# Weight sums of the seven-product feed-forward moved from GpSimd to VectorE, its hidden rows split in place, its residual scaled after the reload, down splits 1408 wide

**Profile.** One profiled execution on the slowest core, in us unless ns is written; L12 is line 12 of the kernel. 1 busy time (PEld: TensorE's weight loads), 2 busy tenths in 40 slices (PEclk: granted clock), 3 DMA queues, 4 the chain that ended last, 5 costly groups with the idle time before them and its releaser, 6 DMA issues.

```text
span 1846.1 us, 24446 instructions
## 1 busy us (share of the span) xinstructions
PE 1789.2 (97%) x9432; PEld 1493.3 (81%) x9432; DVE 1220.4 (66%) x1359; ACT 826.0 (45%) x1000; POOL 550.5 (30%) x551
## 2 busy tenths in 40 slices
PE   4999999999999999999899999999999999999998
PEld 3888888877888687887899998887888877888877
DVE  6556657566889997547888873368772467456452
ACT  3222223247566865326655552256232546234351
POOL 0411111041899641002655630041203921301000
PEclk8999999999999999999999999999999999999999
DMA  8466656464333233443323334365813332552411
GB/s 326 160 189 196 184 169 205 149 207 140 100 104 124 101 128 137 137 146 116 115 92 113 95 101 132 94 199 197 185 47 128 121 97 94 137 173 91 148 46 46
DMA packets 202616, 252.27 MB, mean 137 GB/s; under 512 B 6075, under 2 KB 180955, under 8 KB 200219
## 3 DMA queue, kind: packets, MB, share of 16 engines
q1 hardware_dynamic: 183595, 171.27, 29.0%
q0 software_dynamic: 13904, 55.62, 10.4%
q10 hardware_dynamic: 5024, 24.12, 3.5%
HBM read 229.49 MB, written 21.50 MB: 136 GB/s over the span
## 4 chain that ended last, share of the span: by engine, by line
PE 71%; POOL 8%; issue 8%; DVE 7%; ACT 3%; DMA 2%; SPq 1%; DVEq 0%; POOLq 0%; ACTq 0%
PE ps L2562 23%; PE ps L2761 12%; PE ps L2628 11%; POOL conv_out L548 6%; PE ps L2777 4%; PE ps L2592 3%; PE ps L3013 2%; PE ps L2959 2%; PE ps L3174 2%; PE ps L3092 2%; POOL squares_sum L529 2%; DVE w_lo L1448 1%; DMA w_raw<-in_ffn_w_gate 1%; PE ps L3024 1%; DVE b_lo L1625 1%
## 5 line engine op out<-in xcount | busy, mean ns | idle before, releaser
L1448 DVE TENSOR_TENSOR w_lo<-w_raw,w_hi 128x2048 fp32r<-128x2048 f32 x136 | 317.1, 2332 | 324.0 <-ACT w_hi L695 321.7
L695 ACT ACTIVATE w_hi<-w_raw 128x2048 fp32r<-128x2048 f32 x134 | 256.3, 1913 | 531.6 <-PE ps L2562 189.2
L2562 PE MATMUL ps<-u_hi,w_hi 128*128 128x512 f32 x656 | 257.9, 393 | 0.2 <-DVE w_lo L1448 0.2
L2562 PE MATMUL ps<-u_hi,w_lo 128*128 128x512 f32 x656 | 255.3, 389 | 0.0
L2562 PE MATMUL ps<-u_lo,w_hi 128*128 128x512 f32 x656 | 255.3, 389 | 0.0
L548 POOL TENSOR_TENSOR conv_out<-conv_out,conv_tap 128x512 f32<-128x512 f32 x106 | 168.8, 1592 | 65.2 <-ACT conv_tap L1002 50.5
L2562 PEld LDWEIGHTS ps<-u_hi,w_hi 128*128 128x128 f32 x656 | 123.2, 188 | 27.4 <-issue 1.3
L2562 PEld LDWEIGHTS ps<-u_lo,w_hi 128*128 128x128 f32 x656 | 123.2, 188 | 26.2 <-issue 1.0
L2562 PEld LDWEIGHTS ps<-u_hi,w_lo 128*128 128x128 f32 x656 | 123.2, 188 | 25.7
L2628 PE MATMUL ps<-hid_hi,w_hi 128*128 128x512 f32 x352 | 138.8, 394 | 0.7 <-DVE hid_lo L1597 0.7
L2628 PE MATMUL ps<-hid_hi,w_lo 128*128 128x512 f32 x352 | 137.1, 390 | 0.0
(11 more groups left out here) (600 smaller groups left out, 4279.8 us busy)
## 6 DMA issues: line engine op xcount, KB each, us to landing
w_raw<-in_w_in SPq DMA_DIRECT2D x44, 1024.0 KB, 5.2
ada_raw<-in_ada_w POOLq DMA_DIRECT2D x56, 512.0 KB, 4.9
w_raw<-in_ffn_w_gate SPq DMA_DIRECT2D x22, 1024.0 KB, 5.5
w_raw<-in_ffn_w_up SPq DMA_DIRECT2D x22, 1024.0 KB, 5.2
w_raw<-in_ffn_w_down SPq DMA_DIRECT2D x32, 704.0 KB, 4.6
ada_first<-in_ada_w SPq DMA_DIRECT2D x8, 1024.0 KB, 14.3
w_raw<-in_w_out SPq DMA_DIRECT2D x8, 1024.0 KB, 5.0
w_raw<-in_xa_wk SPq DMA_DIRECT2D x4, 1024.0 KB, 5.1
```

Of the source, the lines that this page charges most:

```text
L695: A(WHI[:, slot], WRAW[:, slot], ACT.Copy).then_inc(s["w_hi"], 1)
L1448: V.tensor_tensor(WLO[:, slot], WRAW[:, slot], WHI[:, slot].bitcast(F32), ALU.subtract).then_inc(s["w_lo"], 1)
L2562: ins = M(PS[:, 2 * j + t, 0:n], w[:, j, at_:at_ + P], a[:, k, 0:n], start=(k == 0 and q == 0), stop=(k == KT - 1 and q == 2))
```

**Timings so far.**

| | before |
|---|---|
| time, median of 3 runs | 1848.18 us |
| time of the profiled execution, its span | 1847.85 us, 1846.1 us |
| busy TensorE, its weight loads | 1789.2 us (97%), 1493.3 us (81%) |
| busy VectorE, ScalarE, GpSimd | 1220.4 (66%), 826.0 (45%), 550.5 us (30%) |
| granted TensorE clock, mean | 0.993 |
| TensorE's share of the chain that ended last | 71% |
| products of the 20 units, first to last start | 887.6 to 1104 us |

**Task.**

```python
def swiglu(u, w_gate, w_up, w_down):
    return (jax.nn.silu(u @ w_gate) * (u @ w_up)) @ w_down

def first_block(x, c, ...):
    ...
    x = layer_norm(DEEPNORM_ALPHA * x + (1 + g2[:, None, :]) * out, ln2_g, ln2_b)

    u = modulate(x, sh3, sc3)
    y = swiglu(u, ffn2_w_gate, ffn2_w_up, ffn2_w_down)
    x = layer_norm(DEEPNORM_ALPHA * x + FFN_RES_WEIGHT * (1 + g3[:, None, :]) * y, ln3_g, ln3_b)
    return x
```

**Patch.** VectorE makes the weight sums in three operations a unit (t1 and t3 in one of 1024 elements, then t2 and t4 of 512), two units' t1 and t3 in a ring; GpSimd makes none. The hidden rows of units 0 to 19 are made in the place of their low parts and split there, except the last pair. The store of the residual to DRAM no longer follows its scaling: it is stored unscaled, and ScalarE scales it after the reload, between the splits of the third and the fourth down chunk. Down chunks are split on 1408 of 2048 columns, those that they hold. The first unit's splits, and the place of the low part of B21 and B22 in VectorE's order, are changed.

```diff
-        TW12 = at("t1_t2", T0 + 8, [P, 2, 4, P])
-        TW34 = at("t3_t4", 44, [P, 2, 4, P])
+        T13 = at("t1_t3", T0 + 4, [P, 2, 2, 4, P])
+        T2F = at("t2", 44, [P, 4, P])
+        T4F = at("t4", 46, [P, 4, P])
+        HLF = at("hid_lo_f32", H0 + 44, [P, FT, L])
+        HF2 = at("hid_f32_last", T0 + 4, [P, 2, L])
+        hid_rows = lambda i: HLF[:, 2 * i:2 * i + 2] if i < 10 else HF2[:]
...
+        columns_used = lambda ph, i, j: CH if ph not in ("down1", "down2") or (isinstance(i, int) and i == 3 and j >= 2) else 11 * P
...
+        unit_out = lambda u: hid_rows(u // 2 + 1) if u % 2 else SIL[:]
...
-        HI_ORDER = [("s1", 0), ("b11", 0), ("t1", 0), ("t2", 0), ("s2", 0), ("s3", 0), ("s4", 0)]
-        LO_ORDER = [("s1", 0), ("b11", 0), ("t1", 0), ("t2", 0), ("s2", 0), ("s4", 0), ("s3", 0), ("t3", 0)]
+        HI_ORDER = [(x, 0) for x in ("s1", "b11", "t1", "s2", "s3", "t2", "s4", "t3")]
+        LO_ORDER = [(x, 0) for x in ("s1", "b11", "t1", "s2", "s3", "t2", "s4", "t3")]
         for u in range(UNITS):
             made = [("b11", u + 1), ("t1", u + 1), ("t4", u), ("t2", u + 1), ("t3", u + 1)]
-            HI_ORDER += made[:1] + [("t3", 0)] * (u == 0) + made[1:]
+            HI_ORDER += made
             LO_ORDER += made
...
-        raw_made = lambda n, u: (s["t_raw"], 4 * u + n)
+        raw_made = lambda what, u: (s["t_raw"], 3 * u + ("t13", "t2", "t4").index(what) + 1)
...
             pool.wait_ge(s["mm"], CB["mix"])
             ln_sum(2, X, lambda f: pair_tile("mix", f))
             ln_squares_sum(2, 2, 6)
-            pool.wait_ge(s["y_ready"], 16)
+            pool.wait_ge(s["ut_ready"], 24)
+            pool.wait_ge(s["uh_ready"], 24)
             pool.dma_start(x_dram, X[:]).then_inc(s["x_store"], 16)
-
-            for u in range(UNITS):
-                raw = unit_raw(u)
-                pool.wait_ge(*unit_load(u))
-                if u:
-                    pool.wait_ge(*lo_made("t1", u - 1))
-                    pool.wait_ge(*raw_made(2, u - 1))
-                else:
-                    pool.wait_ge(s["xn_ready"], 24)
-                nc.gpsimd.tensor_tensor(TW12[:, 0], raw[:, 0:4, P:2 * P], raw[:, 0:4, 0:P], ALU.subtract).then_inc(s["t_raw"], 1)
-                pool.wait_ge(*raw_made(1, u))
-                if u:
-                    pool.wait_ge(*lo_made("t2", u - 1))
-                    pool.wait_ge(*raw_made(4, u - 1))
-                nc.gpsimd.tensor_tensor(TW12[:, 1], raw[:, 4:8, P:2 * P], TW12[:, 0], ALU.subtract).then_inc(s["t_raw"], 1)
-                if u:
-                    pool.wait_ge(*lo_made("t3", u - 1))
-                else:
-                    pool.wait_ge(s["mm"], CB["ffn2"] + 2)
-                nc.gpsimd.tensor_tensor(TW34[:, 0], raw[:, 4:8, P:2 * P], raw[:, 0:4, P:2 * P], ALU.subtract).then_inc(s["t_raw"], 1)
-                pool.wait_ge(*raw_made(2, u))
-                if u:
-                    pool.wait_ge(*lo_made("t4", u - 1))
-                nc.gpsimd.tensor_tensor(TW34[:, 1], raw[:, 4:8, 0:P], TW12[:, 1], ALU.subtract).then_inc(s["t_raw"], 1)
             pool.wait_ge(s["mm"], CB["down2"])
             pool.wait_ge(s["x_store"], 16)
...
+            def residual_in(at_, f):
+                A(X[:, f], X[:, f], ACT.Identity, scale=LNX[:, at_, f:f + 1], bias=LNX[:, at_ + 1, f:f + 1]).then_inc(s["y_ready"], 1)
+
...
-                for f in range(KT):
-                    residual_in(f)
+                if ph == "wka":
+                    for f in range(KT):
+                        residual_in(at_, f)
...
@@ -860,23 +840,22 @@
                 A(SIL[:], PS[:, 0:2], ACT.Silu).then_inc(s["free0"], 1)
                 hi_b11(0)
                 hi_t1(0)
-                hi_t2(0)
                 act.wait_ge(s["x_store"], 16)
                 sum_hi(1, S2H[:])
                 sum_hi(2, S3H[:])
+                hi_t2(0)
+                act.wait_ge(s["mm"], CB["ffn2"] + 2)
+                sum_hi(3, UH[:, 0:4, HALF:L])
                 hi_b2(0)
+                hi_t3(0)
                 act.wait_ge(s["kv_store"], 64)
+                hidden_hi(0)
                 for u in range(UNITS):
                     v = u + 1
                     copy_p1(u)
-                    if u == 0:
-                        sum_hi(3, UH[:, 0:4, HALF:L])
                     if v < UNITS:
                         hi_b11(v)
                     copy_p5(u)
-                    if u == 0:
-                        hi_t3(0)
-                        hidden_hi(0)
                     if v < UNITS:
                         hi_t1(v)
                     hi_t4(u)
@@ -900,12 +879,6 @@
                 hidden_hi(10)
                 first_down_hi(1, unit_done(UNITS - 1))
 
-            def split_only(ph, m, its):
-                with act.Fori(0, its) as i:
-                    for j in range(m):
-                        hi_step(ph, i, m, j)
-
-
...
-                    split_only(ph, 4, 3)
+                    hi_step(ph, 0, 4, 0)
+                    act.wait_ge(s["x_reload"], 16)
+                    for f in range(KT):
+                        residual_in(4, f)
+                    for j in range(1, 4):
+                        hi_step(ph, 0, 4, j)
+                    with act.Fori(1, 3) as i:
+                        for j in range(4):
+                            hi_step(ph, i, 4, j)
                 hi_step(ph, 3, 4, 0)
...
-            def lo(slot, n):
+            def lo(slot, n, used):
 
                 dve.wait_ge(s["w_hi"], n + 1)
-                V.tensor_tensor(WLO[:, slot], WRAW[:, slot], WHI[:, slot].bitcast(F32), ALU.subtract).then_inc(s["w_lo"], 1)
+                V.tensor_tensor(WLO[:, slot, 0:used], WRAW[:, slot, 0:used], WHI[:, slot, 0:used].bitcast(F32), ALU.subtract).then_inc(s["w_lo"], 1)
 
             def lo_step(ph, i, m, j):
-                lo(j % 2, CB[ph] + m * i + (j + 2))
+                lo(j % 2, CB[ph] + m * i + (j + 2), columns_used(ph, i, j))
...
+            def make_t13(u):
+                dve.wait_ge(*unit_load(u))
+                if u >= 2:
+                    dve.wait_ge(*lo_made("t3", u - 2))
+                    dve.wait_ge(*raw_made("t2", u - 2))
+                raw = unit_raw(u)
+                V.tensor_tensor(T13[:, u % 2], raw[:, :, P:2 * P].rearrange("p (h k) n -> p h k n", h=2),
+                                raw[:, 0:4].rearrange("p k (h n) -> p h k n", h=2), ALU.subtract).then_inc(s["t_raw"], 1)
+
+            def make_t2(u):
+                dve.wait_ge(*raw_made("t13", u))
+                if u:
+                    dve.wait_ge(*raw_made("t4", u - 1))
+                    dve.wait_ge(*lo_made("t2", u - 1))
+                else:
+                    dve.wait_ge(s["mm"], CB["ffn2"] + 2)
+                V.tensor_tensor(T2F[:], unit_raw(u)[:, 4:8, P:2 * P], T13[:, u % 2, 0], ALU.subtract).then_inc(s["t_raw"], 1)
+
+            def make_t4(u):
+                dve.wait_ge(*raw_made("t2", u))
+                if u:
+                    dve.wait_ge(*lo_made("t4", u - 1))
+                V.tensor_tensor(T4F[:], unit_raw(u)[:, 4:8, 0:P], T2F[:], ALU.subtract).then_inc(s["t_raw"], 1)
+
             def seven_dve():
 
+                dve.wait_ge(s["xn_ready"], 24)
+                make_t13(0)
                 dve.wait_ge(s["ut_ready"], 24)
                 V.tensor_tensor(SF[:, 0], UF[:, 0:4, HALF:L], UF[:, 4:8, HALF:L], ALU.add).then_inc(s["half_sum"], 1)
+                V.tensor_tensor(SF[:, 2], UF[:, 0:4, 0:HALF], UF[:, 0:4, HALF:L], ALU.subtract).then_inc(s["half_sum"], 1)
                 dve.wait_ge(s["half_sum"], 1)
                 V.tensor_tensor(SF[:, 1], SF[:, 0], UF[:, 0:4, 0:HALF], ALU.subtract).then_inc(s["half_sum"], 1)
-                V.tensor_tensor(SF[:, 2], UF[:, 0:4, 0:HALF], UF[:, 0:4, HALF:L], ALU.subtract).then_inc(s["half_sum"], 1)
-                dve.wait_ge(s["half_sum"], 2)
+                dve.wait_ge(s["half_sum"], 3)
                 V.tensor_tensor(SF[:, 3], UF[:, 4:8, 0:HALF], SF[:, 1], ALU.subtract).then_inc(s["half_sum"], 1)
                 sum_lo(0, S1L[:], S1H[:])
                 lo_b11(0)
                 lo_t1(0)
-                lo_t2(0)
                 sum_lo(1, S2L[:], S2H[:])
+                sum_lo(2, S3L[:], S3H[:])
+                make_t2(0)
                 dve.wait_ge(s["mm"], CB["ffn2"] + 2)
                 dve.wait_ge(s["free0"], UB2)
-                V.tensor_tensor(HF[:], SIL[:], PS[:, 2:4], ALU.mult).then_inc(s["free1"], 1)
+                V.tensor_tensor(hid_rows(0), SIL[:], PS[:, 2:4], ALU.mult).then_inc(s["free1"], 1)
+                lo_t2(0)
+                sum_lo(3, UL[:, 0:4, HALF:L], UH[:, 0:4, HALF:L])
                 lo_b2(0)
-                sum_lo(3, UL[:, 0:4, HALF:L], UH[:, 0:4, HALF:L])
-                sum_lo(2, S3L[:], S3H[:])
+                make_t4(0)
                 lo_t3(0)
                 dve.wait_ge(s["free1"], UB2)
                 hidden_lo(0)
                 for u in range(UNITS):
                     v = u + 1
```

(76 more changed lines are left out.)

**Predicted.** TensorE was taken to bound the seven-product stage and its edges, with about 12 us idle to win. Minus 4, minus 5, plus 1 and nothing sum to minus 8 us: 1840 us, range 1835 to 1845.5.

**Outcome.** The edit saved 0.7% of the run time.

The changed kernel takes 1835.37 us against 1848.18 us, medians; the ratio is 0.993 with a 95% interval of 0.9914 to 0.9945. That is 12.8 us less, where 8 were forecast. One of the changed kernel's five runs took 2243.09 us at a mean granted clock of 0.75; the other four lie between 1834.74 and 1835.44, and the ratio leaves that one out.

A forecast was written before the change was run, and what follows sets the result against it.

The forecast's parts named there:

- What bounds the change, and what can be won: Seven-product stage and its edges: TensorE sets the time; only its idle 6.6 and 5.4 us, about 12, can be won.
- The later units, minus 4: Seven-product stage after the first units: VectorE just fits, so most of TensorE's 5.4 us idle goes, minus 4 us.
- GpSimd as the reason: VectorE's loop: 128x512 subtractions take 1491 ns instead of 679 because GpSimd, working beside them, holds them up.
- VectorE's budget, 9 to 9.8 us a unit against some 10.2 of TensorE's: Seven-product stage: VectorE's old work at short durations, 6.4 to 7.2 us, plus 2.6 us of new sums just fits.
- The first units, minus 5: Stage start: 5.75 us of residual scaling and the store move from ahead of the splits; unit 1's low halves sooner, minus 5.
- The third down chunk, plus 1: Down stage: VectorE waits for the scaled residual before splitting this chunk, which TensorE wants after 15.0 us; plus 1 us.
- The narrower down splits, nothing: Down stage: splitting fewer columns lies beside a TensorE that is already full, so it gains nothing.
- The way to the other side, some 20 us more by a VectorE that paces the stage: Long subtractions not GpSimd's doing: VectorE needs 11.6 us in all 20 units, about 1868 us; slower overall given 0.08.

**Why the prediction was right, and where it was too small.**

The main cause: in the seven-product stage TensorE waited for VectorE, whose operations GpSimd's work had lengthened, and it hardly waits any more. From the stage's first product to its last it took 216.7 us before and 205.5 after: 11.2 of the 12.8 us. Idle subtractions put on GpSimd beside the changed kernel brought a 512-wide subtraction of VectorE's from 0.68 to 1.78 us and cost 38 us, 35.9 of them in the stage; with VectorE's old order and GpSimd idle the stage kept its 205.5 us.

The gain is 4.8 us more than the 8 forecast, and 1835.4 us lies only just inside the range. Against the forecast's terms the later units gave 2.2 us more, the two layer norms 2.4 where nothing was forecast, and the third down chunk took back 0.9 more. About 1 us is left; in the profiled executions it lies almost all before 53 us, where nothing was changed and the granted clock was 0.53 before and 0.64 after (34 to 46 us). Changed kernels with the same code there differ by up to 1.0 us, so that part is most likely chance.

- *What bounds the change, and what can be won.* The forecast said that the idle pieces of TensorE in this stage, 6.6 us in the first units and 5.4 later, are all that can be won. It held for the stage, 11.2 of 12; the layer norms, outside it, gave 0.9 and 1.5 more.
- *The later units, minus 4.* The direction held, the size was off: -6.2. TensorE's waits of 0.8 us in every second unit went altogether. The page models the ends of matmuls, so its idle time (0.64 us at such a wait) was a little less than the starts show (0.80).
- *GpSimd as the reason.* The forecast read the long subtractions as held up by GpSimd, and the idle work put on GpSimd (1.78 us instead of 0.68) shows that. The 97.96 us that it gives as GpSimd's busy time in the later units are ScalarE's; GpSimd was busy 94.78 of 176, which changes nothing in the argument. But it did not see that a small part of the diff cures the same wait by itself. The last product of a unit waits for a sum from PSUM (add_c22), which stood behind a 1024-wide low half (lo_b2) in VectorE's order. With that sum put ahead of that low half in the kernel before, and nothing else, the kernel took 1839.9 us, 8.5 less, with VectorE's operations as long as ever (a 512-wide one 1667 ns): the later units then took 171.0 us against 170.9 in the changed kernel. TensorE did not need a faster VectorE there; it needed one sum before a low half that is used two products later. The move of the sums and the order overlap, so their gains don't add. What the hidden rows' new place and the new order of the first unit's splits do by themselves was not tested.
- *VectorE's budget, 9 to 9.8 us a unit against some 10.2 of TensorE's.* It fits, at the lower end:

```profile
930.00:1080.00 150.00, 150.00 (x1252) 150.00 (x1251) 134.08 (x210) 92.58 (x164) 0.00 (x0) 1.00 0.34 104
```

By 84 of the 1252 matmuls VectorE is busy 9.0 us a unit, and a unit takes 10.1. Back-to-back operations overlap a little, which a sum of durations leaves out: 512-wide subtractions of 0.68 us start 0.60 us apart.
- *The first units, minus 5.* Measured -5.0. With the residual scaled before the store again, and nothing else, the changed kernel took 1839.6 us and these units 5.7 us more; the order of add_c22 and lo_b2 alone, in the kernel before, gave 2.5 there. So this term too has more than one cure, and how its 5.0 us divide among them is open.
- *The third down chunk, plus 1.* The wait is there; the second down stage is 1.9 us longer, and TensorE's wait shows 1.6 of it. The forecast's own sum (reload 8.3, scaling 5.75 and split 1.6 against 15.0) gives 0.65. The chain shows what it left out, start and duration in us:

```profile
1098.85 1.38 ACT w_hi L678
1100.23 5.66 ACT x_res L706 x8
...
1106.16 1.63 DVE w_lo L1429
1107.80 0.04 issue
1107.84 12.31 PE ps L2642 x53
```

The scaling began when ScalarE had made the high half of the third chunk, which waits for the first chunk's end; the reload, issued at 1091.5 us, took 8.1 us and so was in some 0.5 us before. VectorE's low half then follows the last scaling by 0.3 us and takes 1.63.

- *The narrower down splits, nothing.* This step failed. It looked at the down products, where TensorE is full, and not at the two layer norms behind them. There VectorE's sums, and ScalarE's squares of them, follow the last chunk's split: behind the second down stage its high half took 1.38 us instead of 1.91, its low half 1.63 instead of 2.29, and the squares began 1.2 us sooner. TensorE's wait for the sum of squares, before and after, in the first layer norm and then in the second:

```profile
PE ps L2681 <- POOL squares_sum L529: 1.5, 1, 1.5
PE ps L2695 <- POOL squares_sum L535: 0.6, 1, 0.6
...
PE ps L2681 <- POOL squares_sum L529: 1.4, 1, 1.4
PE ps L2695 <- POOL squares_sum L535: 0.2, 1, 0.2
```

With all 2048 columns split again the kernel took 1841.8 us, 6.4 more than the changed one. The layer norms account for 0.9 and 1.7 of it; the third chunk then waits 2.8 us instead of 1.6, and behind that wait, and in the first units, there is time at a lower granted clock (0.50 and 0.60).
- *The way to the other side, some 20 us more by a VectorE that paces the stage*, did not come about, since nothing lengthens its operations now. The idle work put on GpSimd shows how it would have looked: VectorE busy 149.79 of 150 us, and 1873.4 us in all.

**What to carry to other kernels.**

Where one engine's wait ends on a small operation, look first at what stands ahead of that operation in its own queue and when that is wanted: a swap of two operations gave 8.5 us by itself here, where the whole change gave 12.8. Cures of the same wait don't add, so each has to be tried alone before a gain is credited to one. And a shorter operation beside a full TensorE can still pay at the end of its stage, where the next serial piece follows it.

**What the runs showed of the hardware.**

GpSimd's work held up VectorE's operations with two operands in SBUF. With idle 128x512 subtractions put on GpSimd beside the changed kernel, a 512-wide subtraction took 1.78 us, where it took 0.68 without them, and a 256-wide multiplication of two SBUF operands 956 ns, where it took 425; 256-wide additions with one operand in PSUM kept 408 ns. The timeline of VectorE and then of GpSimd in that kernel:

```profile
1000.86 2.21 DVE L1664 TENSOR_TENSOR hid_lo<-hid_lo_f,hid_hi 128x1024 fp32r<-128x1024 f32 x1
1003.00 0.41 DVE L1635 TENSOR_TENSOR silu_gate<-silu_gate,ps 128x256 f32<-128x256 f32 x1
1003.33 0.41 DVE L1641 TENSOR_TENSOR silu_gate<-silu_gate,ps 128x256 f32<-128x256 f32 x1
```
```profile
1000.69 3.52 POOL L575 TENSOR_TENSOR idle<-idle 128x512 f32<-128x512 f32 x2 [2.76 <-DVE t L1692]
```

All three lie inside GpSimd's two operations; the two additions from PSUM are as short as ever. The Trainium skill says in "SBUF — State Buffer", section "Who interferes with whom", that a VectorE instruction with two SBUF inputs contends with a GpSimd instruction that reads SBUF, and that one with at most one such input does not, "outside the 2-port perf modes". These rows agree with both: 2.21 us, where 1.22 is the time alone, and 0.41.

With the down chunks split on all 2048 columns in the changed kernel, TensorE waited 2.8 us for the third of them. Behind that wait the granted clock was 0.50, the lower of the two levels (1.2 GHz), for some 3.5 us, and eight matmuls lost about 1.6 us; after the 1.6 us of the changed kernel it stayed at 1.00. Behind one and the same wait of 2.3 us in the first unit it stayed at 1.00 in the changed kernel and was 0.60 for 3 us in the other. So a wait of TensorE can cost more than its length, and need not.
